# Prompt mLSTM state products: from the heads' stage to the final turns

### Which function is being tuned?

```python
def mlstm_chunk(carry, xs):
    C, n, m = carry
    q, k, v, ig, lf = xs
    ...
    w_s = jnp.exp(b[..., -1:] - b + igT - m_new[..., None])
    decay = jnp.exp(b[..., -1] + m - m_new)
    C_new = decay[..., None, None] * C + jnp.einsum('bhs,bshv,bshd->bhvd', w_s, v, k)
    n_new = decay[..., None] * n + jnp.einsum('bhs,bshd->bhd', w_s, k)
    return (C_new, n_new, m_new), h
...
    y = h + ConvFFN(RMSNorm(h))          # up, conv, SiLU gate, down
    y_prompt = rmsnorm(xp, g_final)
    y_sample = rmsnorm(xs, g_final)
```

### What does the change do?

The two products of each head's prompt state are taken out of the heads' stage. There GpSimd now stores their inputs (`kw` and two blocks of `vt`, 516 numbers for each of 128 partitions, 0.26 MB a head) to a DRAM scratch. Before the next head overwrites them, VectorE and ScalarE wait for these stores. At the start of the second of four up-and-down groups ScalarE's queue loads all eight heads back in one transfer (2.11 MB). The sixteen products run after the last down tile: head 0 between the two halves of the sums of squares, head 1 right after them, heads 2 and 3 behind the fourth final turn, 4 and 5 behind the eighth, 6 and 7 behind the tenth. ScalarE copies two heads at a time out of their bank, between its evictions, and GpSimd stores them. The sample's states stay where they were. The fourth store of y moves from ScalarE's queue to SyncE's.

```diff
@@ TensorE, heads' stage: a_values
-                mm(M[3][:, 0:P + 1], kw[:, 0, :], v[0], True, False)
-                last = mm(M[3][:, 0:P + 1], kw[:, 1, :], v[1], False, True)
                 if e:
+                    if h > 1:
+                        pe.wait_ge(a_cn, h // 2)
                     for n in range(2):
-                        last = mm(M[3][:, (n + 1) * (P + 1):(n + 2) * (P + 1)], kws[:, n, :], v[2])
-                last.then_inc(a_s1, 1)
+                        last = mm(M[3][:, n * (P + 1):(n + 1) * (P + 1)], kws[:, n, :], v[2])
+                    last.then_inc(a_s1, 1)
...
@@ TensorE, behind the last down tile
+                    if n == 4:
+                        pe.wait_ge(a_co, 1)
...
+            def state(h, bank):
+                out = bank[:, (h % 2) * (P + 1):(h % 2 + 1) * (P + 1)]
+                mm(out, sx[:, h, 0:P], sx[:, h, 2 * P:3 * P + 1], True, False)
+                return mm(out, sx[:, h, P:2 * P], sx[:, h, 3 * P + 1:SW], False, True)
+
+            pe.wait_ge(s_in, 16)
+            state(0, M[4])
             for u in range(3):
                 pe.wait_ge(h_sq, 2 * KT + u)
                 last = mm(M[5][:, u:u + 1], h2_all[:, u * P:u * P + P], ones, False, u == 2)
             last.then_inc(sums, 1)
-            y_turns(0, len(Y_BATCHES))
+            state(1, M[4]).then_inc(a_s2, 1)
+            y_turns(0, 4)
+            pe.wait_ge(variances, 4)
+            state(2, M[5])
+            state(3, M[5]).then_inc(a_s2, 1)
+            y_turns(4, 8)
+            pe.wait_ge(a_co, 2)
+            state(4, M[5])
+            state(5, M[5]).then_inc(a_s2, 1)
+            y_turns(8, 10)
+            pe.wait_ge(a_co, 3)
+            state(6, M[5])
+            state(7, M[5]).then_inc(a_s2, 1)
...
@@ ScalarE
+                if h:
+                    act.wait_ge(a_kv, 32 * h)
                 act.copy(vt[:, 0:n, 0:P], M[1][:, 0:n * P].rearrange("p (s v) -> p s v", s=n)).then_inc(a_vn, 1)
-
-            def a_states(h, stored):
-                act.wait_ge(a_s1, h + 1)
-                if stored is not None:
-                    act.wait_ge(a_out, stored)
-                act.copy(co[:, 0, 0:P + 1], M[3][:, 0:P + 1]).then_inc(a_co, 1)
...
+                if g == 1:
+                    act.dma_start(sx[:, :, :], states.rearrange("h p c -> p h c")).then_inc(s_in, 16)
...
+            def state_out(j):
+                act.wait_ge(a_s2, j + 1)
+                bank = M[5] if j else M[4]
+                act.copy(sx[:, 2 * j:2 * j + 2, 0:P + 1], bank[:, 0:2 * (P + 1)].rearrange("p (h c) -> p h c", h=2)).then_inc(a_co, 1)
+
             root(4, 3, fnv)
+            state_out(0)
             act.wait_ge(f_rms, 2)
...
-            y_store(act, 3)
+                if n in (2, 6, 8):
+                    state_out((2, 6, 8).index(n) + 1)
...
@@ VectorE: a_decay
+                if h:
+                    dve.wait_ge(a_kv, 32 * h)
                 dve.tensor_tensor(SD[:, 0:KEYS], M[2][:, 0:KEYS], DE[:, e, 0:KEYS], ALU.mult)
...
@@ GpSimd
-            def a_store(h):
-                wait(a_co, h + 1)
-                pool.dma_start(o["p_C"][h], co[:, 0, 0:P + 1]).then_inc(a_out, 16)
+            def a_keep(h):
+                wait(a_sd, h + 1)
+                wait(a_vn, h + 1)
+                pool.dma_start(states[h][:, 0:2 * P], kw[:, :, :].rearrange("p s d -> p (s d)")).then_inc(a_kv, 16)
+                pool.dma_start(states[h][:, 2 * P:SW].rearrange("p (s c) -> p s c", s=2), vt[:, 0:2, 0:P + 1]).then_inc(a_kv, 16)
...
+            for j in range(MH // 2):
+                pool.wait_ge(a_co, j + 1)
+                pool.dma_start(o["p_C"][2 * j:2 * j + 2].rearrange("h p c -> p h c"), sx[:, 2 * j:2 * j + 2, 0:P + 1]).then_inc(a_out, 16)
```

More of the change, by code:

```diff
@@ L325, in layer @@
         cs = wa("C_state_T", [2, P + 4])
-        co = wa("C_out_T", [3, P + 4])
+        co = wa("C_out_T", [2, P + 4])
         den, hn, ga = wa("denominator", [8]), wa("h_tokens", [3, P]), wa("h_gated", [TP + P])
@@ L336, in a_stored @@
         def a_stored(h):
-            return 64 * (h // 2) + (64 if h % 2 else 16)
+            return 32 * ((h + 1) // 2)
         wp = Region(wb.off, WE)
@@ L379, in layer @@
         ytok = at("y_tokens", R_XN, [3, D])
+        SW = 2 * P + 2 * (P + 1)
+        sx = at("state_inputs", R_BB, [MH, SW])
+        assert MH * SW * 4 <= R_K - R_BB
+        states = nc.dram_tensor("state_scratch", (MH, P, SW), F32, kind="Internal").ap()
         gates = nc.dram_tensor("gate_scratch", (MH, 2, XW), F32, kind="Internal").ap()
@@ L407, in layer @@
         a_pad = sem("a_padding")
+        a_kv, s_in, a_s2 = sem("state_inputs_kept"), sem("state_inputs_in"), sem("prompt_states")
         t_minv = sem("mem_inverse_row_read")
@@ L544, in _ @@
                             load(pl, 2 * e + part, w[:, c0:c1], KD[part])
-            for n in (0, 1, 2, 4):
+            for n in range(5):
                 y_store(sp, n)
@@ L550, in _ @@
             sp.wait_ge(g_mo, 32)
-            sp.wait_ge(a_out, 32 * MH)
+            sp.wait_ge(a_out, 16 * MH + 16 * MH // 2)
             sp.wait_ge(u_out, 16)
@@ L850, in _ @@
                             pe.wait_ge(a_lo, h)
-                            pe.wait_ge(a_co, h)
                             a_scores(before, i if e else i - 1, 1 - e)
@@ L874, in q_probsT @@
                     pe.wait_ge(a_lo, MH)
-                    pe.wait_ge(a_co, MH)
+                    pe.wait_ge(a_cn, MH // 2)
                 pe.wait_ge(q_pn, i + 1)
@@ L903, in _ @@
                     pe.wait_ge(a_lo, MH - 1)
-                    pe.wait_ge(a_co, MH - 1)
                     a_scores(before, MH // 2 - 1, 1)
@@ L1251, in read_head, with a_head @@
                 act.activation(a_sample(i, n)[:, e * CH:e * CH + CH], G[b][:, TP:T], func, scale=scale).then_inc(bank_read[b], 1)
-            def a_head(i, h, e, lo, stored):
+            def a_head(i, h, e, lo):
                 pl = head(i, e)
@@ L1270, in a_head @@
                             act.copy(vns[0:TS, :], M[1][0:TS, 0:256]).then_inc(b_v, 1)
-                    if t == 1:
-                        if h is not None:
-                            a_states(h, stored)
                     if t == 2:
@@ L1285, in _ @@
             kv_stored(act)
-            a_head(0, None, 0, None, None)
+            a_head(0, None, 0, None)
             act.wait_ge(g_mo, 32)
-            a_head(0, 0, 1, None, None)
+            a_head(0, 0, 1, None)
             act.wait_ge(i_acc, I_ADDED[4])
@@ L1293, in _ @@
                     h = i * 2 + (e - 1)
-                    a_head(i, h, e, h, a_stored(h - 1))
+                    a_head(i, h, e, h)
             def q_exps(i):
@@ L1308, in q_pTs @@
                 act.wait_ge(q_pt, i + 1)
+                if i == 0:
+                    act.wait_ge(a_kv, 32 * MH)
                 for e in range(2):
@@ L1334, in _ @@
                 elif t == 1:
-                    a_states(MH - 1, a_stored(MH - 2))
                     a_tokens_scaled(MH - 1)
@@ L1364, in _ @@
             act.wait_ge(q_rope, AH)
-            act.wait_ge(a_out, 32 * MH)
+            act.wait_ge(a_out, 16 * MH)
+            act.wait_ge(a_kv, 32 * MH)
             act.wait_ge(b_vo, 32)
@@ L1851, in a_combine @@
                 if e:
-                    dve.wait_ge(a_s1, h + 1)
-                    dve.wait_ge(a_co, h + 1)
+                    dve.wait_ge(a_s1, h // 2 + 1)
                     if stored is not None:
@@ L1856, in a_combine @@
                     for n in range(2):
-                        last = dve.scalar_tensor_tensor(co[:, 1 + n, 0:P + 1], cs[:, n, 0:P + 1], DEi[:, n, CH - 1:CH],
-                                                        M[3][:, (n + 1) * (P + 1):(n + 2) * (P + 1)], ALU.mult, ALU.add)
+                        last = dve.scalar_tensor_tensor(co[:, n, 0:P + 1], cs[:, n, 0:P + 1], DEi[:, n, CH - 1:CH],
+                                                        M[3][:, n * (P + 1):(n + 1) * (P + 1)], ALU.mult, ALU.add)
                     last.then_inc(a_cn, 1)
@@ L2017, in merge_tiles @@
                                              ALU.mult, ALU.subtract).then_inc(m_lo, 1)
-            dve.wait_ge(a_out, 32 * MH)
+            dve.wait_ge(a_out, 16 * MH)
+            dve.wait_ge(a_kv, 32 * MH)
             dve.wait_ge(b_vo, 32)
@@ L2284, in pair_load @@
                     pool.dma_start(cs[:, e, 0:P + 1], a["C_state_T"][h + e]).then_inc(a_ds, 16)
-            def a_store(h):
-                wait(a_co, h + 1)
-                pool.dma_start(o["p_C"][h], co[:, 0, 0:P + 1]).then_inc(a_out, 16)
+            def a_keep(h):
[3 more added lines that the diff above has]
+                pool.dma_start(states[h][:, 2 * P:SW].rearrange("p (s c) -> p s c", s=2), vt[:, 0:2, 0:P + 1]).then_inc(a_kv, 16)
             def pair_store(i):
-                a_store(i * 2 + 1)
+                a_keep(i * 2 + 1)
                 wait(a_cn, i + 1)
@@ L2294, in pair_store @@
                 for n in range(2):
```

(6 more changed lines are left out.)

### Where does the old version spend its time?

How to read it: one execution, slowest core, us unless ns; L and a number is a source line. 1 busy time by engine, 2 the same in 40 slices (tenths; PEclk the granted TensorE clock), 3 DMA queues, 4 the chain that set the end, 5 groups by cost and what they waited for, 6 DMA issues and landing times.

```text
span 2127.5 us, 39798 instructions
## 1 busy us (share of the span) xinstructions
PE 2119.6 (100%) x14447; PEld 2099.8 (99%) x14447; DVE 1236.3 (58%) x1957; ACT 909.6 (43%) x1553; POOL 116.2 (5%) x176
## 2 busy tenths in 40 slices
PE   9999999999999999999999999999999999999998
PEld 8899999999999999999999999999999999999998
DVE  7857654555644444444455666656665566656675
ACT  6544433334433333333334444444444444444455
POOL 2203301113100000000000000000000000000000
PEclk9999999999999999999999999999999999999999
DMA  8654544544344444444454444454445444454443
GB/s 308 226 178 138 159 143 155 156 140 133 115 146 149 151 147 149 157 141 153 154 197 140 157 140 156 130 166 149 147 135 161 158 141 137 150 165 149 147 140 131
DMA packets 96977, 329.29 MB, mean 155 GB/s; under 512 B 11880, under 2 KB 20584, under 8 KB 96752
## 3 DMA queue, kind: packets, MB, share of 16 engines
q1 hardware_dynamic: 92336, 315.41, 45.1%
q0 software_dynamic: 3968, 9.36, 1.6%
q10 hardware_dynamic: 576, 3.18, 0.4%
HBM read 321.17 MB, written 6.73 MB: 154 GB/s over the span
## 4 chain that ended last, share of the span: by engine, by line
PE 100%; DVE 0%; issue 0%; ACT 0%; DVEq 0%; ACTq 0%
PE bank L578 30%; PE bank L579 30%; PE bank L580 30%; PE bank L639 3%; PE bank L610 1%; PE bank L627 1%; PE bank L628 1%; PE bank L632 1%; PE bank L636 1%; PE bank L972 1%; PE bank L973 1%; PE bank L971 1%; PE bank L612 0%; PE bank L701 0%; PE bank L994 0%; PE bank L615 0%
## 5 line engine op out<-in xcount | busy, mean ns | idle before, releaser
L578 PE MATMUL bank<-xn_hi,w_hi 128*128 128x320 f32 (+1 forms) x3088 | 957.1, 310 | 0.0
L580 PE MATMUL bank<-xn_hi,w_lo 128*128 128x320 f32 (+1 forms) x3088 | 952.5, 308 | 0.0
L579 PE MATMUL bank<-xn_lo,w_hi 128*128 128x320 f32 (+1 forms) x3088 | 952.4, 308 | 0.0
L1487 DVE TENSOR_TENSOR w_lo<-w_raw,w_hi 128x1024 fp32r<-128x1024 f32 x625 | 746.3, 1231 | 310.4 <-ACT w_hi L1022 308.1
L1022 ACT CAST w_hi<-w_raw 128x1024 fp32r<-128x1024 f32 x625 | 631.4, 1048 | 181.1 <-PE bank L580 151.6
L578 PEld LDWEIGHTS bank<-xn_hi,w_hi 128*128 128x128 f32 x3088 | 579.9, 188 | 3.1 <-issue 2.6
L579 PEld LDWEIGHTS bank<-xn_lo,w_hi 128*128 128x128 f32 x3088 | 580.0, 188 | 0.4
L580 PEld LDWEIGHTS bank<-xn_hi,w_lo 128*128 128x128 f32 x3088 | 579.8, 188 | 0.0
L578 PE MATMUL bank<-y_hi,w_hi 128*128 128x320 f32 x616 | 189.9, 308 | 0.0
L580 PE MATMUL bank<-y_hi,w_lo 128*128 128x320 f32 x616 | 189.9, 308 | 0.0
L579 PE MATMUL bank<-y_lo,w_hi 128*128 128x320 f32 x616 | 189.9, 308 | 0.0
(11 more groups left out here) (387 smaller groups left out, 2003.3 us busy)
## 6 DMA issues: line engine op xcount, KB each, us to landing
w_raw<-in_w_in SPq DMA_DIRECT2D x210, 512.0 KB, 3.7
w_raw<-in_w_up SPq DMA_DIRECT2D x176, 512.0 KB, 3.5
w_raw<-in_w_down SPq DMA_DIRECT2D x64, 512.0 KB, 3.5
w_raw<-in_w_branch SPq DMA_DIRECT2D x48, 512.0 KB, 3.3
w_raw<-in_w_mem SPq DMA_DIRECT2D x32, 512.0 KB, 5.7
w_raw<-in_w_out SPq DMA_DIRECT2D x32, 512.0 KB, 4.0
w_raw<-in_w_down SPq DMA_DIRECT2D x64, 192.0 KB, 3.1
xT<-in_xT SPq DMA_DIRECT2D x4, 640.0 KB, 8.9
```

Source lines behind the costliest of these rows:

```text
L578: pe.matmul(out, h, hi[:, k0 + k, c0:n], start=un == 0 and k == 0, stop=False)
L579: pe.matmul(out, h, lo[:, k0 + k, c0:n], start=False, stop=False)
L580: last = pe.matmul(out, l, hi[:, k0 + k, c0:n], start=False, stop=un == len(units) - 1 and k == nk - 1)
L1487: dve.tensor_tensor(wlo[:, pl.slot(j), :, :], raw[:, pl.slot(j), :, :], f32(whi[:, pl.slot(j), :, :]), ALU.subtract).then_inc(w_lo, 1)
```

### How long did it take before?

| | before |
|---|---|
| median of three runs | 2128.98 us |
| the profiled execution's own time | 2129.13 us |
| its span in the trace | 2127.5 us |
| TensorE (PE) busy | 2119.6 us (100%) |
| VectorE (DVE) busy | 1236.3 us (58%) |
| ScalarE (ACT) busy | 909.6 us (43%) |
| GpSimd (POOL) busy | 116.2 us (5%) |
| moved by DMA | 329.29 MB, mean 155 GB/s |
| granted TensorE clock | 0.999 |

### What happened to the run time?

The edit hardly moved the run time (+0.15%).

The changed kernel takes 2132.27 us (median of 22 runs, 2131.89 to 2133.13), the kernel before 2129.02 us on the same chips (22 runs, 2128.75 to 2129.62). The ratio is 1.0015 with a 95% interval of 1.0009 to 1.0021: 3.25 us slower. The profiled execution took 2132.06 us, its span is 2130.5 us.

The account below looks back on a forecast made before the run. TensorE was taken to bound the heads' stage, and the transfers the end, with TensorE having little room. Terms -3.6 + 1.8 = -1.8 us gave 2127.2 us, between 2125.0 and 2130.3.

Parts of the forecast that it names:

- The gain in the heads' stage: In the TensorE-bound heads' stage, taking out two products of 0.45 us per head saves 3.6 us over eight heads.
- No cost was forecast: Heads' stage and later read-back: no wait from new stores of 0.26 MB a head or the 2.11 MB read back.
- The strongest way to a slower kernel: Read-back shares DMA engines with the weights; TensorE waits 5.3 us for a weight tile, giving about 2132.5 us.
- the closing one: End of the kernel: heads 6 and 7, their copy and GpSimd's store end near 2128.2 us, against transfers ending near 2126.4.
- The sum: Whole kernel: -3.6 us in the heads' stage plus 1.8 us of tail growth gives -1.8 us.
- The tail's own growth: Behind the last tile, added products, copy and 0.53 MB of states lengthen the tail by about 1.8 us.
- TensorE's delay: Final turns: head 0 adds some 0.3 us, heads 1 to 5 5 x 0.45 us; last y store about 2.5 us later.
- the last step: End of the tail: heads 6 and 7, their copy of about 0.4 us, and GpSimd's store end near 2128.2 us.
- the queue would have drained in part: Final stores: while TensorE's delay holds back the last store of y to near 2124.9 us, the transfer queue partly empties.
- the forecast end: End of the tail: GpSimd's store of heads 6 and 7 ends near 2128.2 us.
- some 400: Final stores from 2120 us on: transfers run at about 400 GB/s, so 0.53 MB of states take about 1.3 us.
- the end of the data in the kernel before: End of the tail: transfers ended near 2126.4 us before the change, the baseline for the forecast end near 2128.2.

### Why was the prediction wrong?

The main cause of the slowdown is GpSimd's DRAIN at the end of the program. Moving the last state stores to the final turns made a GpSimd instruction end at 2122.2 us, where the last one had ended at 2040.5; the DRAIN behind it lasts until 2130.2 us, 3.6 us after SyncE, with every transfer landed, was ready to close (2126.6). With the same four stores issued by SyncE the kernel took 2129.25 us instead of 2132.27; one late GpSimd store added to the kernel before took it from 2129.14 to 2133.31 us, and a late memset alone, with no transfer, from 2129.07 to 2130.93.

- The gain in the heads' stage was forecast as 3.6 us, 0.45 us for each head. It was right: the sums behind the last tile start 3.9 us earlier in the changed kernel, and with the tail's products and copies left out the kernel took 2125.69 us, 3.45 us under the kernel before (six of its ten runs 3.4 to 3.9 us under it, the other four 1.8 to 2.2, for a reason that stays open).
- No cost was forecast from the new stores and the read-back. That was right within the same numbers. The read-back took 15.2 us to land, and still TensorE did not wait for a weight tile: it was busy in all of the 25 us from 1405 to 1430. The strongest way to a slower kernel that the prediction named, TensorE held up by the read-back at about 2132.5 us, came close to the time by accident; its mechanism did not occur.
- The step that failed is the closing one, that the kernel ends when GpSimd's last state store has landed. The program ends at a barrier, and GpSimd's DRAIN in front of it still lasted 3.6 us when SyncE, with the last transfer landed, was ready to close. The sum had no term for it. The row was in the trace of the kernel before, a GpSimd DRAIN of 7620 ns at 2039.9 us, hidden by 80 us of other engines' work; the change moved it onto the critical path. It cost 3.0 us by the kernel in which SyncE issues the stores, and 3.6 us by the wait in the trace; the first is the smaller, as the last store lands later in the trace of that kernel (2127.4 us against 2126.2, of which 0.5 us is a later start of the tail).
- The tail's own growth was forecast as 1.8 us and measured 3.2 us in the trace (from the sums behind the last tile to SyncE's readiness to close: 15.3 us against 12.1) and 3.56 us by the runs (the kernel with SyncE's stores less the one without the tail's work). TensorE's delay was sized well: the last store of y left 9.41 us after the last tile's end (2120.72 - 2111.31), against 7.07 us before, so 2.34 us later where 2.5 was forecast.
- What was sized too small in the tail is the last step, from the copy of the last states to their landing, on the view that the queue would have drained in part by then: the forecast end leaves some 2.9 us for it (an estimate: 2128.2 less TensorE's last turn at 2121.43, its delay of 2.55, the 0.9 of heads 6 and 7 and the copy's 0.4), and it took 5.0 us (2121.2 to 2126.2). The transfers flowed at 277 to 403 GB/s where some 400 was assumed, the state stores took 4.6 us in the median from issue to landing, where the state stores of the kernel before had taken 1.9 us in the heads' stage for half the bytes, and the last store of y 5.0 us. For a store of 132 KB the Trainium skill ("DMA: Bandwidth & Descriptors", section "Anatomy of one DMA — SWDGE (gpsimd) path") gives 2.0 us plus the bytes at 436 GB/s, an estimate of 2.3 us, and of 2.4 us for the conv store's 176 KB. The conv store's measured 2.2 us in a quieter stretch are near that; the 4.6 us among the last stores of y are not. Also, the forecast set the landing of the last store against the end of the data in the kernel before, read as 2126.4 us; the data end at 2126.7 there, and land at 2127.1.

The terms by the runs: -3.45 us for the heads' stage, +3.56 us for the tail, +3.0 us for the DRAIN. That these add up to the slowdown is no check, since each is the step from one measured kernel to the next. The trace of the changed kernel alone divides it much the same: -3.9 us to the end of the down projection, +3.2 us from there to SyncE's readiness, +3.6 us of waiting for GpSimd's DRAIN, so a single term is known to half a us or so. Without the DRAIN the move gives nothing that the runs can tell (2129.25 us against 2129.14): what TensorE saves in one stage it, and the transfers, pay back in the other. What GpSimd's DRAIN does in its 7 to 9 us stays open, and so does why it lasts longer behind late transfers than behind a memset at the same place.

### What carries over to other kernels?

Before work is moved to the end of a program, look in the trace for the DRAIN of the engine that is to do it: on GpSimd it took 7.0 us or more behind the last instruction in every trace here, even behind a memset, and it is free only while something else runs that much longer. Late stores were better issued by the engine with a short DRAIN (SyncE's took 7 ns). And the products that were moved from a TensorE-bound stage to an end where TensorE and the transfers bound the time saved nothing by that: price the new place by the same rows as the old.

### What did the runs show of the hardware?

- GpSimd's DRAIN in front of the final barrier ended 7.0 us behind its last instruction when that was a late memset; 7.0, 7.7 and 8.0 us behind it when it was a store some 80 us ahead of the end; and 8.05 to 9.1 us behind it when it was a transfer issued among the last stores, whether of 132 KB (8.05, 8.9 and 9.1 us) or of 256 bytes (8.8 us). Each is one traced execution. At the start of the program GpSimd's DRAIN took 0.18 us.
- One late GpSimd store added to the kernel before cost as much with 256 bytes as with 132 KB: 2133.07 against 2133.31 us. With the small one the last store of y landed about 2 us later than with a late memset in its place (SyncE was ready at 2129.4 us against 2127.4, of which 0.4 us is a later start of the tail); why was not tried.
- The four state stores of 516-byte rows moved as 192 packets when GpSimd issued them. With SyncE issuing them the whole tail moved as 1809 packets instead of 913, and its transfers ended at about 2126.3 us against 2125.1, of which 0.5 us is a later start of the tail.
